# Four output-projection blocks moved into the last state-space steps, and the product of B and C put in another PSUM bank

**Trace summary.** The page is one execution under the profiler, slowest core; times in us unless marked ns, Lnnn a source line. Parts: engine busy times, 40 slices in busy tenths (PEclk is TensorE's granted clock), DMA queues, the critical chain, the costliest instruction groups (busy, mean ns, idle before and its releaser), DMA issues.

```text
span 4231.8 us, 54686 instructions
## 1 busy us (share of the span) xinstructions
PE 3975.5 (94%) x21234; PEld 2227.0 (53%) x21264; DVE 2240.3 (53%) x4580; ACT 1084.3 (26%) x2250; POOL 66.9 (2%) x124
## 2 busy tenths in 40 slices
PE   7999997888999999999999998978889999999997
PEld 4545554567555555555554455546665555554553
DVE  4256666547354545454553566674463644445446
ACT  2245553335110000000022565524341100000001
POOL 0000000000000000000000000000000000000000
PEclk8999998999999999999999999989999999999998
DMA  6233111323322231121132121122323111011111
GB/s 225 83 126 135 43 54 38 118 89 118 106 81 90 90 117 64 40 75 40 41 119 79 58 74 46 56 79 97 116 64 105 62 41 41 31 40 57 68 35 60
DMA packets 128066, 327.94 MB, mean 77 GB/s; under 512 B 10816, under 2 KB 61696, under 8 KB 121280
## 3 DMA queue, kind: packets, MB, share of 16 engines
q1 hardware_dynamic: 107968, 268.79, 18.3%
q0 software_dynamic: 9792, 35.86, 2.2%
q10 hardware_dynamic: 10048, 19.80, 1.6%
HBM read 261.42 MB, written 54.47 MB: 75 GB/s over the span
## 4 chain that ended last, share of the span: by engine, by line
PE 78%; DVE 12%; DVEq 3%; ACT 3%; issue 2%; ACTq 1%; DMA 1%; SPq 0%
PE PS L1379 36%; PE PS L863 11%; PE PS L1343 5%; PE PS L1402 4%; DVE big L2015 3%; DVE big L2018 2%; PE PS L848 2%; DVE big L2194 2%; PE PS L972 2%; PE PS L1283 1%; PE PS L1472 1%; DVE hT L2018 1%; PE PS L901 1%; PE PS L1303 1%; PE PS L797 1%
## 5 line engine op out<-in xcount | busy, mean ns | idle before, releaser
L863 PE MATMUL PS<-hT,ring 128*128 128x512 f32 (+1 forms) x2304 | 839.6, 509 | 2.8 <-ACTq L1698 2.8
L863 PEld LDWEIGHTS PS<-hT,ring 128*128 128x128 f32 x2304 | 369.9, 195 | 321.9 <-issue 305.7
L1379 PE MATMUL PS<-hT,ring 128*128 128x512 f32 x832 | 369.4, 595 | 7.3 <-issue 7.2
L1379 PE MATMUL PS<-xT 128*128 128x512 f32 x704 | 309.9, 592 | 3.3 <-DVEq L2758 2.7
L1379 PE MATMUL PS<-hT,xT 128*128 128x512 f32 x704 | 310.8, 594 | 0.0
L1379 PEld LDWEIGHTS PS<-hT,ring 128*128 128x128 f32 x832 | 157.5, 191 | 208.8 <-issue 208.8
L1732 ACT ACTIVATE big<-xT,tk 128x896 bf16<-128x896 f32 (+2 forms) x192 | 231.8, 1207 | 55.3 <-DVEq L2211 43.8
L2194 DVE TENSOR_SCALAR_CACHE_REDUCE big<-xT,tk 128x384 bf16<-128x384 f32 (+5 forms) x262 | 215.2, 821 | 26.0 <-issue 0.7
L1343 PE MATMUL PS<-big,ring 128*128 128x512 f32 x512 | 227.4, 600 | 0.0
L1379 PEld LDWEIGHTS PS<-xT 128*128 128x128 f32 x704 | 133.5, 190 | 172.7 <-issue 167.8
L1543 ACT ACTIVATE big<-big 128x1152 f32<-128x1152 f32 x72 | 83.7, 1163 | 543.7 <-DVEq L2941 529.6
(11 more groups left out here) (391 smaller groups left out, 5371.8 us busy)
## 6 DMA issues: line engine op xcount, KB each, us to landing
big<-in_w_ada SPq DMA_DIRECT2D x80, 512.0 KB, 6.1
ring<-in_w_in SPq DMA_DIRECT2D x54, 512.0 KB, 3.5
scr<-big POOLq DMA_DIRECT2D x40, 576.0 KB, 3.4
ring<-in_w_gate SPq DMA_DIRECT2D x44, 512.0 KB, 3.6
ring<-in_w_up SPq DMA_DIRECT2D x44, 512.0 KB, 4.5
ring<-in_w_out SPq DMA_DIRECT2D x32, 512.0 KB, 3.5
hT<-in_kcache SPq DMA_DIRECT2D x16, 1024.0 KB, 6.3
hT<-in_vcache SPq DMA_DIRECT2D x16, 1024.0 KB, 7.0
```

Of the source, the lines that this page charges most:

```text
L863: x = mm(PS[:, o:o + m], w[:, k, :], hT[:, k, c0:c0 + m], start=(k == 0), stop=(k == KT - 1))
L1379: i = mm(bank(b), w[:, k, :], x[:, k, :], start=(k == 0), stop=(k == n - 1))
```

**Timings so far.**

| what | value |
|---|---|
| time, median of 3 runs | 4234.88 us (4228.93 to 4235.29) |
| the profiled execution: time, span | 4233.96 us, 4231.8 us |
| TensorE matmuls busy | 3975.5 us, 94% |
| VectorE busy | 2240.3 us, 53% |
| ScalarE busy | 1084.3 us, 26% |
| TensorE on the chain that ended last | 78% |
| VectorE on it | 12% |
| granted TensorE clock, mean | 0.973 |

**Task.**

```python
def trunk_layer(x, c, pos, ...):
    h = rms_norm(x, norm1_g) * (1 + scale1) + shift1
    u = h @ w_in
    ...
    ssm_out, ssm_conv_new, ssm_h = ssd_mixer(s_z, s_xbc, s_dt, ...)
    mix = jnp.concatenate([gdn_out, att, ssm_out], axis=-1)
    x = x + gate1 * (mix @ w_out)
    h2 = rms_norm(x, norm2_g) * (1 + scale2) + shift2
    ...
```

**Patch.** In steps 6 to 9 TensorE does `out_half(0..3, 0)` at the end of the step, all four in bank 3. With one bank, block `n` waits for the residual addition of block `n - 1`. VectorE does those additions at the end of steps 7, 8 and 9; the fourth comes after the loop. The product of B and C moves from bank 3 to the second half of bank 0, beside the transposes of B. So `rows` waits for `prep` (VectorE's `decayed` has read the product) before its transposes overwrite bank 0, and `decayed` waits for `bnr` (ScalarE has read the transposes of B). After the loop the wait for all nine tiles stands before the second `hs` product, and the first four `hs` products have no block behind them.

```diff
+EARLY = 4
...
                 if l == 0:
+                    sp.wait_ge(*s["fin"].at(l, NT))
                     sp.dma_start(par_next, a["par"][1][:, 0:64]).then_inc(*par_next_in.up())
...
+                def out_half(n, c, k0, k1):
+                    w = use_w(R_OUT + KT * c + n)
+                    early = c == 0 and n < EARLY
+                    if k0 == 0 and n >= (1 if early else 2):
+                        pe.wait_ge(*wout_added.at(l, out_at(c, n - (1 if early else 2))))
+                    for k in range(k0, k1):
+                        i = mm(bank(3 if early else 2 * c + n % 2), w[:, k, :], mixT[:, k, 512 * c:512 * c + 512],
+                               start=(k == 0), stop=(k == KT - 1))
+                    if k1 == KT:
+                        i.then_inc(*wout_done.up())
...
                         if t:
                             pe.wait_ge(*s["acted"].at(l, t))
-                            pe.wait_ge(*s["bnr"].at(l, t))
                         for q in range(2):
...
+                        if t:
+                            pe.wait_ge(*s["prep"].at(l, t))
                         for c in range(4):
                             i = nc.tensor.transpose(PS[:, c * 128:(c + 1) * 128], sl[q3][:, c, :], ident)
...
                         for c in range(2):
-                            i = mm(PS[:, 1536 + c * 128:1664 + c * 128], sl[q3][:, 4 + c, :], sl[q3][:, 6 + c, :],
+                            i = mm(PS[:, 256 + c * 128:384 + c * 128], sl[q3][:, 4 + c, :], sl[q3][:, 6 + c, :],
                                    start=True, stop=True)
                         i.then_inc(*s["cb"].up())
...
                         if 1 <= i <= 8:
                             grow(i - 1)
+                        if i == 6:
+                            pe.wait_ge(*s["fin"].at(l, 4))
+                        if 6 <= i <= 9:
+                            out_half(i - 6, 0, 0, KT)
                         yield
...
                 advance(lanes)
-                pe.wait_ge(*s["fin"].at(l, NT))
...
                     if n == 0:
                         pe.wait_ge(*s["bm"].at(l, 1))
-                    if n >= 2:
+                    elif n == 1:
+                        pe.wait_ge(*s["fin"].at(l, NT))
+                    else:
                         pe.wait_ge(*s["hsd"].at(l, n - 1))
...
-                    out_half(n, 0)
+                    if n >= EARLY:
+                        out_half(n, 0, 0, KT)
...
+                def residual(pos, c):
+                    m = M_ORDER[pos]
+                    dv.wait_ge(*wout_done.at(l, out_at(c, pos)))
+                    if c == 0 and pos == 0:
+                        dv.wait_ge(*x_back.at(l, 2))
+                    xx = xT[:, m, 512 * c:512 * c + 512]
+                    stt(xx, bank(3 if c == 0 and pos < EARLY else 2 * c + pos % 2), mod[:, 16 + m, 0:1], xx, ALU.mult, ALU.add)
+                    dr().then_inc(*wout_added.up())
...
                     def decayed(t):
-                        dv.wait_ge(*s["cb"].at(l, t + 1))
+                        dv.wait_ge(*s["bnr"].at(l, t + 1))
                         dv.wait_ge(*s["acted"].at(l, t + 1))
                         for q in range(2):
                             w = seg[t % 2][:, 4 * q:4 * q + 4, :]
-                            tt_(w, w, m3(PS[:, 1536 + q * 128:1664 + q * 128], 4), ALU.mult)
+                            tt_(w, w, m3(PS[:, 256 + q * 128:384 + q * 128], 4), ALU.mult)
                         dr().then_inc(*s["prep"].up())
...
                             dr().then_inc(*s["bm"].up())
+                        if 7 <= i < 10:
+                            residual(i - 7, 0)
                         yield
...
-                    residual(pos, 0)
+                    if pos >= EARLY - 1:
+                        residual(pos, 0)
```

More of the change, by code:

```diff
@@ L1336, in norm2_sum_of @@
                     mm(PS[:, c * 512:c * 512 + m], ones, x, start=True, stop=True).then_inc(*norm_sum.up())
-                def out_half(n, c):
-                    w = use_w(R_OUT + KT * c + n)
-                    if n >= 2:
[L1341 to L1345, removed]
                 def out_samples(n):
@@ L1364, in _ @@
                     i.then_inc(*s["hs"].up())
-                    out_half(n, 0)
+                    if n >= EARLY:
+                        out_half(n, 0, 0, KT)
                 for n in range(KT):
-                    out_half(n, 1)
+                    out_half(n, 1, 0, KT)
                     if n < KT - KEPT:
@@ L2678, in _ @@
                 advance(lanes)
[L2680 to L2687, removed]
                 def sample_residual(pos):
```

**Effect.** New time over old: 1.0043, so close to no change.

| what | before | after |
|---|---|---|
| time, median of 5 runs each | 4233.92 us (4228.93 to 4235.29) | 4251.27 us (4247.56 to 4257.44) |
| ratio, 95% interval | | 1.0043 (1.0032 to 1.0055) |
| the profiled execution: time, span | 4233.96, 4231.8 us | 4247.56, 4245.4 us |
| TensorE matmuls busy | 3975.5 us | 3984.8 us |
| VectorE busy | 2240.3 us | 2239.4 us |

A forecast was written before the change was run, and what follows sets the result against it. TensorE was taken to bound the kernel around the change. Terms of 3.4 + 2.4 - 1.9 + 1.3 + 0.4 + 3.7 = 9.3 us per layer, about 18 for two, gave 4250 us, between 4238 and 4262.

The forecast's parts named there:

- Only waits count: Moving four blocks of 6.87 us from behind the loop into it leaves TensorE's work as it was.
- The wait in steps 7 and 8: In step 7 TensorE stands still about 3.9 us for the residual addition; net losses 3.4 us there, 2.4 in step 8.
- step 7: Loop step with block 1: `grow` ends at 1032.83, the addition near 1036.7; net loss about 3.4 us.
- Step 8: Loop step with block 2: loses about 2.4 us net, since it gets the 1.54 us wait of step 9 back.
- The wait at the loop's end stays: In step 9 the block waits behind `bm`, starts near 1058.4, later than `back` did; the 5.09 us stay.
- The clock behind the waits: Two more idle stretches lower the granted clock behind them: about 3.7 us, from a block of 8.91 against 6.87 us.
- The small terms: Around the loop's end: 1.9 us regained in the tail, 1.3 lost on `hs` products, 0.4 on the `prep` wait.
- The wait for `prep`: The `prep` wait costs 0.4 us in the sum per layer.
- The `hs` products: In the tail behind the loop, `hs` products without blocks between them cost 1.3 us.
- The loop's end: The tail behind the loop regains about 1.9 us, since two later waits overlap.
- The sum: 3.4 + 2.4 - 1.9 + 1.3 + 0.4 + 3.7 = 9.3 us lost per layer, about 18 for two, less if the clock holds.
- The strongest way to the other side: If additions come early enough, blocks fill about 8 us of waits per layer: about 4215 us; faster was given 0.07.

**Why the prediction was right.**

The main cause of the 17 us: the four early blocks share one PSUM bank, so each waits for the residual addition of the one before, and that addition is the last thing VectorE does in the step. The blocks, numbered 0 to 3, stand in steps 6 to 9, and blocks 1 to 3 wait: TensorE stood still 28.2 us in front of six blocks, three in each layer, and was spared 7.9 us of older waits per layer. With only the three additions put first in VectorE's steps, and the blocks and the bank left alone, the kernel took 4211.32 us, against 4251.27 with them last and about 4235 before the change.

- **Only waits count.** The prediction said that moving blocks of 6.87 us into the loop leaves TensorE's work as it was. So it was: with a single block moved, and no addition to wait for, the kernel took 4231.71 us, the same as before within the measurement, and the loop step with that block was longer by 6.8 us.
- **The wait in steps 7 and 8** (blocks 1 and 2). Forecast: TensorE stands still about 3.9 us, from the end of `grow`, its last work in the step, to the end of VectorE's `carry` and the addition. Measured: 4.14 and 4.17 us. Net of what the steps were to gain back, and without the clock, step 7 was put at 3.4 us and came to 4.3 (6.6 less the 2.3 that block 1 lost at the lower clock). The prediction does not say where the half microsecond between 3.9 and 3.4 was to come back, and it did not: the wait of 0.68 us in front of `grow` stayed. Step 8 was put at 2.4 us, since an old wait of 1.54 us goes, and came to 2.6 (4.1 less 1.5).
- **The wait at the loop's end stays.** Forecast: block 3 stands behind VectorE's products for `bm` and starts later than the loop's last transposes did, so the 5.09 us that TensorE waited there before are not filled. Measured: a wait of 5.79 us in front of block 3. With the additions first, block 3 did fill it and the transposes followed at once, so the wait was there to be had; the place of the addition alone barred it.
- **The clock behind the waits.** Forecast: 3.7 us per layer for two more blocks at a lower clock, from one block that took 8.91 us behind a 5.09 us wait. Measured: blocks 1 and 2 took 9.30 and 8.52 us against 7.03 at full clock, together 3.8 more; block 3, 8.55 us, takes the place of the slow block that the kernel before had too. Filling most of all three waits with matmuls that nobody reads brought the granted clock in those stretches from between 0.79 and 0.86 up to 1.00, the blocks to 7.1 us, and the kernel from 4251.27 to 4239.12 us.
- **The small terms.** The prediction gives hardly any working for them. The wait for `prep`, which comes with the new place of the product of B and C, was put at 0.4 us; it cost 0.5 us in each of two steps of a layer, and with that move alone the kernel took 4231.96 us, which shows no loss. The `hs` products (short state updates of the samples) without blocks between them were to cost 1.3 us and cost about that: five took 5.66 us, at 0.87 us each when nothing waits. The loop's end was to regain 1.9 us and regained about 2.7, about 1 us of it because the first `hs` product no longer ran at the lower clock (2.07 us before, 1.03 after).
- **The sum.** Forecast at 9.3 us per layer, it was 10.2 in the stretch from the loop's first `sums` to block 4, the first block that stayed behind the loop. That the total came so near is in part luck: step 7 and `prep` cost 0.9 and 0.6 us more than forecast, and the loop's end gave back 0.8 more. The 4250 us against 4251.27 is luck too in its last few us, for two layers lost 20 us there and the medians differ by 17.
- **The strongest way to the other side** named the condition rightly: if the additions come early enough, the blocks fill the waits and the time is about 4215 us. With the additions first it was 4211.32 us. In the kernel as changed the condition did not hold, which the order of VectorE's step tells without a run.

On the granted clock, the Trainium skill ("TensorE: Matmul & The Clock Gate", section "Part 1: The HAM clock gate") says that TensorE's clock has two levels, 1.2 and 2.4 GHz, that the lower one is the default and that activity releases it. The traces here agree: behind waits of 4.14 to 5.79 us the blocks begin with weight loads 0.86 us apart, at a granted clock of 0.50, and end with them 0.43 us apart, at 1.00; with TensorE kept working they run at 1.00 from the first.

A wait between an addition and the next block in the same bank is needed in any case, since the block overwrites the sums that the addition reads. The Trainium skill ("PSUM — Partial Sum Buffer", section "PSUM bank collisions raise a hardware error") adds that TensorE must not write a bank while another engine reads it on the same partitions. No run here tries it.

**What to carry to other kernels.**

When work is moved into a loop and given a single buffer, look where the consumer stands in the other engine's step: what frees the buffer belongs in that engine's first idle gap, not at the end of its step, else the producer, which does its work in program order, stands until the consumer's step is over. Here the same move was worth +17 or -24 us by the place of three additions of 0.75 us in each layer. And waits of 4.14 to 5.79 us on TensorE cost more here than their length, since the matmuls behind them started at the lower clock: a block took 8.52 to 9.30 us instead of 7.03.

**What was not expected of the hardware.**

The price of the lower clock is not one number per wait: behind waits of 4.14, 4.17 and 5.79 us the block took 9.30, 8.52 and 8.55 us, so the longest wait was not the dearest. Within the first wait the granted clock already averaged 0.72 (1037.0 to 1041.1 us), within the other two 0.94 and 0.96. And matmuls with no use, 14 per layer, made the changed kernel some 12 us faster (4251.27 to 4239.12 us).
